# Adding up a norm's eight squares on VectorE, with one column sum on TensorE, in a two-block transformer kernel

## The chip, the cores and the metric

The kernel runs on one core of a Trainium2 chip. The metric is device time in microseconds (us) of one execution. Before the change three runs took 1893.94, 1895.72 and 1896.86 us, so the median is 1895.72 us. The engines of a core are called by their names in the profile: PE is TensorE (its weight loads are PEld), DVE is VectorE, ACT is ScalarE, POOL is GpSimd, SP is SyncE, which here issues most DMAs.

## The reference, cut to what matters

Two transformer blocks for 256 tokens of width 1024, in float32. The first has a SwiGLU feed-forward, two kinds of attention side by side, and a second feed-forward; the second has a long convolution and a gated recurrence side by side, and a layer of small experts chosen by product keys. In the second block 16 more tokens stand ahead. What matters here is the norm, which appears nine times:

```python
def rmsnorm(x, g):
    xf = x.astype(jnp.float32)
    y = xf * lax.rsqrt(jnp.mean(xf * xf, axis=-1, keepdims=True) + EPS)
    return (y * g.astype(jnp.float32)).astype(x.dtype)

h = rmsnorm(x, g_pre_ffn1)                                                # norm 0
x = x + 0.5 * rmsnorm(swiglu(h, w_gu1, w_down1), g_post_ffn1)             # norm 1
h = rmsnorm(x, g_pre_mix)                                                 # norm 2
x = x + rmsnorm(merged @ w_out, g_post_mix)                               # norm 3
h = rmsnorm(x, g_pre_ffn2)                                                # norm 4
x = x + 0.5 * rmsnorm(swiglu(h, w_gu2, w_down2), g_post_ffn2)             # norm 5
# second block: norm 6 ahead of its input products (272 tokens),
# norm 7 ahead of the experts, norm 8 at the end
```

## The kernel before, in words

Activations lie transposed: a tile `x[:, k, :]` holds 128 of the 1024 features on the partitions and the tokens in the free dimension, so KT = 8 tiles (k = 0 to 7) make the width. T is 256 tokens, L is 272, P is 128.

Weights come in chunks of 512 KB, 128 x 1024 float32, through a ring of 6 slots that SP fills. Each chunk is split in two: ACT writes a rounded high half (L601), and POOL (`lo`, L485 to L490) or DVE (`lo`, L1042) writes the low half, the chunk less its high half, to `ring_lo`. A fixed plan says which chunk's low half is whose. A product on TensorE (L1660, L1661, L1662) then takes three matmuls, and it waits for the low half of its chunk.

The work is written out by hand for each engine, in the order in which that engine does it, with semaphores between the engines. No scheduler moves anything. A norm n goes through the engines so:

- ACT squares eight tiles (`squared_in`, L559) into a buffer `squares_at(n)`, in `arena` or `sq`, and counts `sq_ready`. For norms 0, 2 and 4 this goes with the high halves of the scaled input (L581), for norms 1, 3 and 5 it reads products in PSUM, as their tiles are finished.
- PE adds the features up (`sum_of`, L1683 to L1692): the squares' tile is the stationary operand, a column of ones the moving one, so a matmul 128 x 1 gives the sums of 128 tokens. Per tile k there are two (three in norm 6), 16 or 24 a norm, all into the same columns of PSUM bank 6. In float32 each of them goes as two passes, and the trace shows two rows for it.
- ACT takes the root (L565), DVE the reciprocal (`inverse_root`, L983), PE spreads it to all partitions (`spread_rstd`, L1681), and DVE uses it: `keep_rstd` (L990), `residual` (L1007 multiplies, L1012 adds to x) or `norm_in` (L997, L999).

Where `sum_of` stands in TensorE's order differs. For norm 0 it is a block between the first two half products and the third. For norms 1 and 5 it stands at the end of the feed-forward (`second` with `end`), two tiles of it ahead of the last product. For norm 3 it is put between the tiles of the output product, and for norms 7 and 8 behind them. For norms 2, 4 and 6 it is part of `opening` (L1706 to L1733), which begins a product before the norm is known: on high halves of the unscaled input (L1717, L1718), with the sum of tile k behind step k + 1, and last the low halves of the input (L1729). After norms 1, 3 and 5 PE does six small matmuls (`warm_up`, L1704) while it waits.

DVE makes the low halves of the scaled inputs (`scaled_lo`, L1022; `early_low`, L1017), and those of some weights.

## Time and profile before

| | |
|---|---|
| median of three runs | 1895.72 us |
| the profiled execution's own time | 1895.07 us |
| its span, first to last instruction | 1893.2 us |
| mean granted clock of TensorE | 0.984 |
| PE busy | 1840.7 us, 97% of the span |
| DVE, ACT, POOL busy | 1142.9, 852.3, 825.6 us |
| column sums (L1690) on the chain that ended last | 1% of the span |

Busy time says how long an engine had an instruction at work; an engine may be busy and yet nobody waits for it. The chain that ended last is followed back from the last instruction to whatever released it, and so says what the end waited for. The granted clock is 1.00 at TensorE's full 2.4 GHz and 0.50 at its lower level, 1.2 GHz. Times in the timeline count from the start of the span; a row with x3 stands for three instructions of a kind, one after the other, and in brackets is the idle time before it, with what ended it.

### The profile page before, as it was taken

What the parts mean: (1) busy time and instruction counts of PE and PEld (TensorE: products, weight loads), DVE (VectorE), ACT (ScalarE), POOL (GpSimd) and SP (SyncE); (2) the same over time, 40 slices, a digit from 0 to 9 for tenths busy, and PEclk for the clock granted to TensorE, in tenths of its full rate; (3) what the DMA queues carried; (4) which work ended last, traced back from release to release, by engine and by line L of the source; (5) the groups of instructions that cost most, each with busy time, mean ns of one, the idle gap of its engine ahead of it and who ended that gap; (6) DMA issues with size and microseconds to landing.
All of it is one profiled execution on the core that took longest, in us unless ns stands there. A gap on an engine that the chain in (4) does not pass through costs nothing.

```text
span 1893.2 us, 38564 instructions
## 1 busy us (share of the span) xinstructions
PE 1840.7 (97%) x14454; PEld 1768.9 (93%) x14454; DVE 1142.9 (60%) x2121; ACT 852.3 (45%) x1319; POOL 825.6 (44%) x337
## 2 busy tenths in 40 slices
PE   8999999999999999999999999899999999999998
PEld 7999997887899999996998999899999999999998
DVE  4665553566325656656753799989995555544434
ACT  4344542454454434758434455444433333334443
POOL 2666575743284666450003688600004444444442
PEclk8999999999999999999999999999999999999998
DMA  6555443532243555343454455443435555555553
GB/s 242 167 186 182 148 156 112 169 121 68 89 157 132 181 186 186 123 158 101 139 175 159 163 182 185 155 132 125 133 121 182 180 185 182 183 187 182 186 185 104
DMA packets 83906, 297.67 MB, mean 157 GB/s; under 512 B 10244, under 2 KB 12709, under 8 KB 83558
## 3 DMA queue, kind: packets, MB, share of 16 engines
q1 hardware_dynamic: 81376, 290.49, 46.5%
q10 hardware_dynamic: 2438, 5.89, 0.8%
q8 instruction: 65, 1.06, 0.2%
q14 instruction: 27, 0.22, 0.0%
HBM read 295.30 MB, written 1.05 MB: 157 GB/s over the span
## 4 chain that ended last, share of the span: by engine, by line
PE 79%; POOL 9%; issue 5%; DVE 5%; ACT 1%; DMA 0%; POOLq 0%; DVEq 0%; SPq 0%; ACTq 0%
PE ps L1660 21%; PE ps L1662 21%; PE ps L1661 21%; POOL ring_lo L490 9%; PE ps L2165 2%; PE ps L1876 2%; PE ps L1690 1%; DVE ring_lo L1042 1%; PE ps L1842 1%; PE ps L2048 1%; PE ps L1717 1%; PE ps L1718 1%; PE ps L1650 1%; PE ps L1819 1%; PE ps L1924 1%
## 5 line engine op out<-in xcount | busy, mean ns | idle before, releaser
L1662 PE MATMUL ps<-h_hi,ring_lo 128*128 128x256 f32 (+1 forms) x2432 | 688.3, 283 | 0.0
L490 POOL TENSOR_TENSOR ring_lo<-ring,peer_split 128x1024 fp32r<-128x1024 f32 x128 | 315.0, 2461 | 485.0 <-ACT peer_split L601 479.6
L1662 PEld LDWEIGHTS ps<-h_hi,ring_lo 128*128 128x128 f32 x2432 | 462.2, 190 | 0.0
L490 POOL TENSOR_TENSOR ring_lo<-ring,main_hi 128x1024 fp32r<-128x1024 f32 x113 | 283.4, 2508 | 241.8 <-ACT main_hi L601 234.6
L601 ACT ACTIVATE peer_split<-ring 128x1024 fp32r<-128x1024 f32 x256 | 270.1, 1055 | 217.2 <-PE ps L1662 217.1
L490 POOL TENSOR_TENSOR ring_lo<-ring,more_hi 128x1024 fp32r<-128x1024 f32 x87 | 226.1, 2599 | 316.6 <-ACT more_hi L601 312.5
L1660 PE MATMUL ps<-h_hi,peer_split 128*128 128x256 f32 x1024 | 293.0, 286 | 6.6 <-DVE ring_lo L1042 4.5
L1660 PE MATMUL ps<-peer_split 128*128 128x256 f32 x1024 | 289.5, 283 | 0.1
L1662 PE MATMUL ps<-peer_split,ring_lo 128*128 128x256 f32 x1024 | 289.1, 282 | 0.0
L1661 PE MATMUL ps<-h_lo,peer_split 128*128 128x256 f32 x1024 | 288.3, 282 | 0.0
L1661 PE MATMUL ps<-peer_split 128*128 128x256 f32 x1024 | 288.1, 281 | 0.0
L1660 PE MATMUL ps<-h_hi,main_hi 128*128 128x256 f32 (+1 forms) x776 | 224.5, 289 | 2.9 <-ACT arena L894 2.9
L601 ACT ACTIVATE main_hi<-ring 128x1024 fp32r<-128x1024 f32 x159 | 167.5, 1057 | 125.6 <-DMA ring<-in_stream 74.9
L1661 PE MATMUL ps<-h_lo,main_hi 128*128 128x256 f32 (+1 forms) x776 | 219.4, 283 | 0.0
L1660 PEld LDWEIGHTS ps<-h_hi,peer_split 128*128 128x128 f32 x1024 | 194.4, 190 | 8.7 <-issue 5.3
L1661 PEld LDWEIGHTS ps<-h_lo,peer_split 128*128 128x128 f32 x1024 | 194.5, 190 | 0.0
L1661 PEld LDWEIGHTS ps<-peer_split 128*128 128x128 f32 x1024 | 194.5, 190 | 0.0
L1660 PEld LDWEIGHTS ps<-peer_split 128*128 128x128 f32 x1024 | 193.5, 189 | 0.3 <-DVE ring_lo L1042 0.3
L1662 PEld LDWEIGHTS ps<-peer_split,ring_lo 128*128 128x128 f32 x1024 | 193.1, 189 | 0.0
L1660 PE MATMUL ps<-h_hi,more_hi 128*128 128x256 f32 (+1 forms) x552 | 160.6, 291 | 3.7 <-issue 3.4
L1042 DVE TENSOR_TENSOR ring_lo<-ring,peer_split 128x1024 fp32r<-128x1024 f32 x128 | 155.7, 1218 | 8.1 <-ACT peer_split L601 8.1
L1660 PEld LDWEIGHTS ps<-h_hi,main_hi 128*128 128x128 f32 x776 | 148.0, 191 | 11.0 <-issue 6.8
(369 smaller groups left out, 3784.0 us busy)
## 6 DMA issues: line engine op xcount, KB each, us to landing
ring<-in_stream SPq DMA_DIRECT2D x550, 512.0 KB, 3.3
arena<-in_decay ACTq DMA_DIRECT2D x1, 1536.0 KB
x<-in_x SPq DMA_DIRECT2D x4, 256.0 KB, 5.7
arena<-in_keys ACTq DMA_DIRECT2D x1, 1024.0 KB, 5.9
out<-h SPq DMA_DIRECT2D x4, 256.0 KB, 2.3
aux<-in_dft ACTq DMA_DIRECT2D x1, 816.0 KB
aux<-in_idft ACTq DMA_DIRECT2D x1, 768.0 KB
arena<-in_mask ACTq DMA_DIRECT2D x1, 768.0 KB, 5.1
```

Of the source, the lines that this page charges most:

```text
L490: nc.gpsimd.tensor_tensor(ring_lo[:, c % NS, :], ring[:, c % NS, :], hi_part(c).bitcast(F32), ALU.subtract).then_inc(lo_pool, 1)
L601: A(hi_part(c), ring[:, c % NS, :], ACT.Copy).then_inc(hi_ready, 1)
L1042: V.tensor_tensor(ring_lo[:, c % NS, :], ring[:, c % NS, :], hi_part(c).bitcast(F32), ALU.subtract).then_inc(lo_dve, 1)
L1650: ins = M(out, ring[:, c % NS, slot_cols + k * P:slot_cols + (k + 1) * P], rhs(k), start=(k == 0), stop=(k == nk - 1))
L1660: M(out, w_hi, parts[0], start=start, stop=False, skip_group_check=True)
L1661: M(out, w_hi, parts[1], start=False, stop=False, skip_group_check=True)
L1662: return M(out, w_lo, parts[0], start=False, stop=stop, skip_group_check=True)
L1690: ins = M(ps[0:tn, 6, t:t + 1], squares_at(n)[:, k, t0:t0 + tn], ones[:, 0:1], start=(k == 0 and t == 0), stop=(k == KT - 1), skip_group_c ...
L1717: M(out, hi_part(c)[:, k * P:(k + 1) * P], parts(k)[0], start=(k == 0 and begins[m]), stop=False, skip_group_check=True)
L1718: M(out, ring_lo[:, c % NS, k * P:(k + 1) * P], parts(k)[0], start=False, stop=False, skip_group_check=True)
L1876: ins = M(ps[:, b0 + 2 * t + n, 0:w], h_parts[a][:, k, tokens], b[:, n * 512:n * 512 + w], start=(k == 0 and m == 0), stop=(k == KT - 1 an ...
L2165: ins = M(quad_bank(q)[:, m * P:(m + 1) * P], sels[q % 2][0][:, m, :], sels[q % 2][1][:, m, :], start=True, stop=True)
```

## The change

VectorE gets a new step, `add_square(n, k)`: it waits for square k, and from the second addition on for the addition before it, and adds the square to the first tile of the buffer. Seven such additions a norm, 63 in all, count `sq_added`. TensorE's `sum_of` is then called once a norm, waits for the seventh addition, and does two matmuls (three in norm 6) on the first tile, so 19 in place of 152. The additions stand in VectorE's order where the diff shows it: in norm 0 behind its two low halves of weights, in norms 1, 3 and 5 ahead of `residual`, in norms 2 and 4 among the low halves of the input, which are put back by three, in norm 6 ahead of the low halves of the input, with the reciprocal in their middle, in norms 7 and 8 among the additions to x. In norm 6 the sum stands at step 9 of the opening and the spread at step 14, before at step 11. (The first hunk, which declares the semaphore `sq_added`, is left out.)

```diff
--- before
+++ after
@@ -976,13 +977,31 @@
                 ins.then_inc(dve_step, 1)
                 dve.wait_ge(dve_step, steps[0])
 
-            def inverse_root(n, w):
+            def inverse(n, w):
 
                 dve.wait_ge(std_ready, n + 1)
                 for p, c in token_tiles(w):
                     ins = V.reciprocal(rstd_t[0:p, c], root_t[0:p, c])
                 ins.then_inc(rstd_ready, 1)
+
+            def inverse_root(n, w):
+
+                if n != 6:
+                    inverse(n, w)
                 dve.wait_ge(rstd_spread, n + 1)
+
+            def add_square(n, k, w=T):
+
+                dve.wait_ge(sq_ready, KT * n + k + 1)
+                if k > 1:
+                    dve.wait_ge(sq_added, (KT - 1) * n + k - 1)
+                V.tensor_tensor(squares_at(n)[:, 0, 0:w], squares_at(n)[:, 0, 0:w], squares_at(n)[:, k, 0:w], ALU.add).then_inc(sq_added, 1)
+
+            def add_squares(n, after=lambda k: None, w=T):
+
+                for k in range(1, KT):
+                    add_square(n, k, w)
+                    after(k)
 
             def keep_rstd(n):
 
@@ -1050,6 +1069,7 @@
                 scaled_lo(0, k, "g_pre_ffn1")
             lo(0)
             lo(1)
+            add_squares(0)
             keep_rstd(0)
 
             def rope_angles():
@@ -1108,8 +1128,10 @@
                         turn_of(m, i, 2)
 
             ffn(0, START["ffn1"])
+            add_squares(1)
             residual(1)
-            for k in range(KT):
+            add_squares(2, lambda k: scaled_lo(1, k - 3, "g_pre_mix") if k >= 3 else None)
+            for k in range(KT - 3, KT):
                 scaled_lo(1, k, "g_pre_mix")
             keep_rstd(2)
             dve.wait_ge(rope_sin, 2)
@@ -1275,13 +1297,19 @@
                 if n:
                     merged_low(n - 1)
             merged_low(KT - 1)
+            add_squares(3)
             residual(3)
-            for k in range(KT):
+            add_squares(4, lambda k: scaled_lo(2, k - 3, "g_pre_ffn2") if k >= 3 else None)
+            for k in range(KT - 3, KT):
                 scaled_lo(2, k, "g_pre_ffn2")
             keep_rstd(4)
             ffn(1, START["ffn2"])
+            add_squares(5)
             residual(5)
+            add_squares(6, w=L)
             for k in range(KT):
+                if k == KT // 2:
+                    inverse(6, L)
                 early_low(0, k, early_rgx, x[:, k, :], NORMS[6])
             norm_in(6, NORMS[6], lambda k: x[:, k, :], lambda k: h[:, k, :], L)
 
@@ -1438,6 +1466,9 @@
                     lo(START["out2"] + n + 3)
                 dve.wait_ge(chunk_done, START["out2"] + n + 1)
                 V.tensor_tensor(real(x, n), real(x, n), ps[:, n % 4, 0:T], ALU.add).then_inc(x_ready, 1)
+                if n > 1:
+                    add_square(7, n - 1)
+            add_square(7, KT - 1)
             dve.wait_ge(x_ready, 32)
             norm_in(7, NORMS[7], lambda k: real(x, k), lambda k: real(h, k), T)
             input_lo(4)
@@ -1631,6 +1662,13 @@
                 elif n % 2 == 0:
                     dve.wait_ge(chunk_done, N_CHUNKS)
                 V.tensor_tensor(real(x, n), real(x, n), acc(n), ALU.add).then_inc(x_ready, 1)
+                if n == 3:
+                    add_square(8, 1)
+                elif n == 5:
+                    for k in (2, 3, 4):
+                        add_square(8, k)
+            for k in (5, 6, 7):
+                add_square(8, k)
             dve.wait_ge(x_ready, 40)
             norm_in(8, NORMS[8], lambda k: real(x, k), lambda k: real(h, k), T)
 
@@ -1680,16 +1718,15 @@
 
                 return M(out, column.to_broadcast([tn, P]), ident[0:tn, 0:tn], start=True, stop=True)
 
-            def sum_of(n, k, w=T):
-
-                if n and k == 0:
+            def sum_of(n, w=T):
+
+                if n:
                     pe.wait_ge(std_ready, n)
-                pe.wait_ge(sq_ready, KT * n + k + 1)
+                pe.wait_ge(sq_added, (KT - 1) * (n + 1))
                 for t, (t0, tn) in enumerate(LT[0:2] if w == T else LT):
 
-                    ins = M(ps[0:tn, 6, t:t + 1], squares_at(n)[:, k, t0:t0 + tn], ones[:, 0:1], start=(k == 0 and t == 0), stop=(k == KT - 1), skip_group_check=True)
-                if k == KT - 1:
-                    ins.then_inc(ssq_ready, 1)
+                    ins = M(ps[0:tn, 6, t:t + 1], squares_at(n)[:, 0, t0:t0 + tn], ones[:, 0:1], start=(t == 0), stop=True, skip_group_check=True)
+                ins.then_inc(ssq_ready, 1)
 
             def spread_rstd(n, w=T):
 
@@ -1703,7 +1740,7 @@
                 for _ in range(n):
                     M(ps[:, 6, T:T + P], ident, ident, start=True, stop=True)
 
-            def opening(first, outs, begins, parts, hi_sem, lo_sem, seen, n=None, late=(0, 0, 0, 0), w=T, spread_at=None):
+            def opening(first, outs, begins, parts, hi_sem, lo_sem, seen, n=None, late=(0, 0, 0, 0), w=T, sum_at=None, spread_at=None):
 
                 for step in range(KT + max(late)):
                     if step < KT:
@@ -1716,12 +1753,12 @@
                             low(c)
                         M(out, hi_part(c)[:, k * P:(k + 1) * P], parts(k)[0], start=(k == 0 and begins[m]), stop=False, skip_group_check=True)
                         M(out, ring_lo[:, c % NS, k * P:(k + 1) * P], parts(k)[0], start=False, stop=False, skip_group_check=True)
-                    if n is not None and 1 <= step <= KT:
-                        sum_of(n, step - 1, w)
+                    if step == sum_at:
+                        sum_of(n, w)
                     if step == spread_at:
                         spread_rstd(n, w)
-                if n is not None and not max(late):
-                    sum_of(n, KT - 1, w)
+                if n is not None and sum_at is None:
+                    sum_of(n, w)
                 for pair in range(0, len(outs), 2):
                     for k in range(KT):
                         pe.wait_ge(lo_sem, seen + k + 1)
@@ -1761,13 +1798,9 @@
                         ins = product(acc(t), c, t * P, (ffn_act[0][:, buf, :], ffn_act[1][:, buf, :]), begin and t % 2 == 0, end)
                         if end and t % 2 and t < KT - 1:
                             ins.then_inc(y_done, 1)
-                        if end and t == 6:
-                            sum_of(4 * f + 1, 0)
-                            sum_of(4 * f + 1, 1)
                     ins.then_inc(chunk_done, 1)
                     if end:
-                        for k in range(2, KT):
-                            sum_of(4 * f + 1, k)
+                        sum_of(4 * f + 1)
 
                 def turn(m, i=0, step=0):
 
@@ -1779,8 +1812,7 @@
                 if f == 0:
                     half(0, 0, 0)
                     half(0, 0, 1)
-                    for k in range(KT):
-                        sum_of(0, k)
+                    sum_of(0)
                     half(1, 1, 0)
                     spread_rstd(0)
                     half(1, 1, 1)
@@ -1992,11 +2024,7 @@
             opening(START["out1"], [acc(0), acc(1)], (True, False), merged_of, merged_hi, merged_lo, 0)
             for n in range(2, KT):
                 tile(START["out1"] + n, acc(n), merged_of).then_inc(chunk_done, 1)
-                if n % 2 and n > 1:
-                    sum_of(3, n - 3)
-                    sum_of(3, n - 2)
-            for k in range(KT - 2, KT):
-                sum_of(3, k)
+            sum_of(3)
             spread_rstd(3)
             warm_up(6)
             ffn(1, START["ffn2"])
@@ -2004,7 +2032,7 @@
             warm_up(6)
 
             opening(START["rgx"], [in2_bank(m)[:, 0:L] for m in range(4)], (True,) * 4, lambda k: (early_rgx[0][:, k, :], early_rgx[1][:, k, :]),
-                    early_hi, early_lo, 0, 6, (0, 0, KT, KT), L, KT + 3)
+                    early_hi, early_lo, 0, 6, (0, 0, KT, KT), L, KT + 1, KT + 6)
             for n in range(4, RT):
                 if n >= 6:
                     pe.wait_ge(rg_conv, n - 5)
@@ -2096,8 +2124,7 @@
                 tile(START["out2"] + n, ps[:, n % 4, 0:T], merged2_of).then_inc(chunk_done, 1)
 
 
-            for k in range(KT):
-                sum_of(7, k)
+            sum_of(7)
             pe.wait_ge(x_ready, 32)
             spread_rstd(7)
             def key_scores(n):
@@ -2190,8 +2217,7 @@
                     first(NA + m, i, 6)
                     second(NA + m - 1, i=i, step=6)
             second(NK - 1, end=True)
-            for k in range(KT):
-                sum_of(8, k)
+            sum_of(8)
             spread_rstd(8)
 
 
```

Three places show the order. In the first, VectorE's order at the start of the kernel (norm 0): `h_lo` are low halves of the input, `ring_lo` of the weights. Before, and after:

```order
L1022 SCALAR_TENSOR_TENSOR h_lo<-x,cols,h_hi 128x256 x8
L1042 TENSOR_TENSOR ring_lo<-ring,more_hi 128x1024 x2
L983 RECIPROCAL stat<-stat 128x2
L990 COPY rstd_out<-ps 128x256
L1065 TENSOR_TENSOR small<-cols 128x1 x2
```

```order
L1041 SCALAR_TENSOR_TENSOR h_lo<-x,cols,h_hi 128x256 x8
L1061 TENSOR_TENSOR ring_lo<-ring,more_hi 128x1024 x2
L998 TENSOR_TENSOR arena<-arena 128x256 x7
L984 RECIPROCAL stat<-stat 128x2
L1009 COPY rstd_out<-ps 128x256
L1085 TENSOR_TENSOR small<-cols 128x1 x2
```

The seven additions stand as one block between the two low halves of weights and the reciprocal.

The second place is TensorE's order at the end of the first feed-forward (norm 1), from the products of its last tiles to the opening of the next stage. Before, and after:

```order
L1690 MATMUL ps<-square,sq 128x1 x4
L1660 MATMUL ps<-ffn_part,main_hi 128x256
L1661 MATMUL ps<-ffn_part,main_hi 128x256
L1662 MATMUL ps<-ffn_part,ring_lo 128x256
L1690 MATMUL ps<-square,sq 128x1 x12
L1681 MATMUL ps<-square,stat 128x128 x2
L1704 MATMUL ps<-square 128x128 x6
L1717 MATMUL ps<-h_hi,more_hi 128x256
```

```order
L1698 MATMUL ps<-ffn_part,main_hi 128x256
L1699 MATMUL ps<-ffn_part,main_hi 128x256
L1700 MATMUL ps<-ffn_part,ring_lo 128x256
L1728 MATMUL ps<-square,sq 128x1 x2
L1719 MATMUL ps<-square,stat 128x128 x2
L1741 MATMUL ps<-square 128x128 x6
L1754 MATMUL ps<-h_hi,more_hi 128x256
```

Sixteen sums in two pieces became one pair behind the last product.

The third place is TensorE's order in the last steps of the opening behind norm 2. Before, and after:

```order
L1718 MATMUL ps<-h_hi,ring_lo 128x256
L1690 MATMUL ps<-square,arena 128x1 x2
L1717 MATMUL ps<-h_hi,more_hi 128x256
L1718 MATMUL ps<-h_hi,ring_lo 128x256
L1717 MATMUL ps<-h_hi,main_hi 128x256
L1718 MATMUL ps<-h_hi,ring_lo 128x256
L1690 MATMUL ps<-square,arena 128x1 x2
```

```order
L1754 MATMUL ps<-h_hi,main_hi 128x256
L1755 MATMUL ps<-h_hi,ring_lo 128x256
L1754 MATMUL ps<-h_hi,main_hi 128x256
L1755 MATMUL ps<-h_hi,ring_lo 128x256
L1754 MATMUL ps<-h_hi,main_hi 128x256
L1755 MATMUL ps<-h_hi,ring_lo 128x256
L1728 MATMUL ps<-square,arena 128x1 x2
L1766 MATMUL ps<-h_lo,more_hi 128x256 x16
```

The pairs between the steps are gone, and one pair stands ahead of the low halves of h.

## Rows read from the trace of the kernel before

**Rows 1.** The page: the chain that ended last, by engine.

```profile
PE 79%; POOL 9%; issue 5%; DVE 5%; ACT 1%; DMA 0%; POOLq 0%; DVEq 0%; SPq 0%; ACTq 0%
```

**Rows 2.** Line L1690: who waited for it (us, times).

```profile
  ACT stat L565: 30.6, 9
```

**Rows 3.** Timeline, 1142 to 1156: start, us, engine, line, operation [idle <-releaser].

```profile
1142.23 2.41 POOL L490 TENSOR_TENSOR ring_lo<-ring,peer_split 128x1024 fp32r<-128x1024 f32 x1 [0.16 <-POOL ring_lo L490]
1144.80 2.40 POOL L490 TENSOR_TENSOR ring_lo<-ring,peer_split 128x1024 fp32r<-128x1024 f32 x1 [0.16 <-POOL ring_lo L490]
...
1142.27 2.53 DVE L1483 TENSOR_SCALAR arena<-arena 128x256 f32<-128x256 f32 x1
1144.83 2.66 DVE L1484 SCALAR_TENSOR_TENSOR arena<-arena 128x256 f32<-128x256 f32 x1
...
1155.18 0.43 DVE L1488 TENSOR_TENSOR arena<-arena 128x256 f32<-128x256 f32 x1
```

**Rows 4.** Timeline, norm 0.

```profile
12.94 1.23 DVE L1042 TENSOR_TENSOR ring_lo<-ring,more_hi 128x1024 fp32r<-128x1024 f32 x1 [0.95 <-ACT more_hi L601]
15.23 2.41 POOL L490 TENSOR_TENSOR ring_lo<-ring,more_hi 128x1024 fp32r<-128x1024 f32 x1 [13.85 <-ACT more_hi L601]
...
20.27 2.34 POOL L490 TENSOR_TENSOR ring_lo<-ring,main_hi 128x1024 fp32r<-128x1024 f32 x1 [0.17 <-POOL ring_lo L490]
19.36 3.95 PE L1690 MATMUL ps<-square,arena 128*128 128x1 f32 x32
```

**Rows 5.** Windows: stretch, us; busy us of PE, PEld, DVE, ACT, POOL; clock, DMA.

```profile
23.20:29.30 6.10, 6.10 (x30) 6.10 (x31) 0.17 (x1) 1.55 (x2) 0.00 (x0) 0.50 0.53 131
1029.40:1034.50 5.10, 5.10 (x45) 5.10 (x45) 0.00 (x0) 0.00 (x0) 2.20 (x1) 1.00 0.00 0
```

**Rows 6.** Timeline, norm 1.

```profile
217.01 2.38 POOL L490 TENSOR_TENSOR ring_lo<-ring,more_hi 128x1024 fp32r<-128x1024 f32 x1 [1.79 <-ACT more_hi L601]
219.92 2.35 POOL L490 TENSOR_TENSOR ring_lo<-ring,main_hi 128x1024 fp32r<-128x1024 f32 x1 [0.53 <-ACT main_hi L601]
222.41 0.26 ACT L565 ACTIVATE stat<-ps,small 128x2 f32<-128x2 f32 x1 [1.18 <-PE ps L1690]
222.92 0.71 PE L1681 MATMUL ps<-square,stat 128*128 128x128 f32 x4 [0.55 <-DVE stat L983]
```

**Rows 7.** Windows and timeline, openings of norms 2 and 4.

```profile
229.20:238.00 8.80, 8.80 (x78) 8.80 (x78) 3.19 (x9) 3.13 (x9) 0.00 (x0) 1.00 0.01 2
571.00:579.50 8.50, 8.50 (x76) 8.50 (x75) 3.28 (x9) 1.61 (x5) 0.00 (x0) 1.00 0.01 2
230.09 0.50 PE L1690 MATMUL ps<-square,arena 128*128 128x1 f32 x4
```

**Rows 8.** Timeline, norm 3.

```profile
556.89 7.32 POOL L490 TENSOR_TENSOR ring_lo<-ring,more_hi 128x1024 fp32r<-128x1024 f32 x3
564.30 0.26 ACT L565 ACTIVATE stat<-ps,small 128x2 f32<-128x2 f32 x1 [0.29 <-PE ps L1690]
```

**Rows 9.** Timeline, norm 5.

```profile
767.11 2.35 POOL L490 TENSOR_TENSOR ring_lo<-ring,main_hi 128x1024 fp32r<-128x1024 f32 x1 [0.62 <-ACT main_hi L601]
769.61 0.26 ACT L565 ACTIVATE stat<-ps,small 128x2 f32<-128x2 f32 x1 [1.18 <-PE ps L1690]
```

**Rows 10.** Timeline, norms 6, 7 and 8.

```profile
777.16 0.63 PE L1690 MATMUL ps<-square,sq 128*128 128x1 f32 x6
1014.86 2.41 POOL L490 TENSOR_TENSOR ring_lo<-ring,more_hi 128x1024 fp32r<-128x1024 f32 x1 [183.05 <-ACT more_hi L601]
1021.73 0.26 ACT L565 ACTIVATE stat<-ps,small 128x2 f32<-128x2 f32 x1 [1.66 <-PE ps L1690]
1878.66 2.89 DVE L1633 TENSOR_TENSOR x<-x,ps 128x256 f32<-128x256 f32 x8 [1.08 <-PE ps L1662]
1886.06 1.22 PE L1681 MATMUL ps<-square,stat 128*128 128x128 f32 x4 [0.62 <-DVE stat L983]
```

**Rows 11.** Timeline, POOL behind norm 7.

```profile
1028.14 3.45 POOL L490 TENSOR_TENSOR ring_lo<-ring,main_hi 128x1024 fp32r<-128x1024 f32 x1 [3.34 <-ACT main_hi L601]
```

More of the change, by code:

```diff
@@ L325, in build @@
         act_step = sem("act_step")
-        sq_ready, ssq_ready, std_ready = sem("sq_ready"), sem("ssq_ready"), sem("std_ready")
+        sq_ready, sq_added = sem("sq_ready"), sem("sq_added")
+        ssq_ready, std_ready = sem("ssq_ready"), sem("std_ready")
         rstd_ready, rstd_spread = sem("rstd_ready"), sem("rstd_spread")
```

## Prediction

> **What bounds the kernel now.** I read the chain of waits first: 79% of the span hangs on TensorE and 9% on POOL's subtractions that make the low halves of the weights [rows 1]. So time is won where TensorE's queue gets shorter, and lost where TensorE waits for a chain on another engine. The view of the column sums' line [rows 2] names who waited for them: nobody but ScalarE's root, 30.6 us in 9 times. That is all that this step can hold; the question is what takes its place. The change puts seven VectorE additions per norm there, with both inputs in SBUF. So the third view is how such an instruction goes beside POOL, which also reads SBUF [rows 3], and then, norm by norm, what POOL does in the stretch in which the additions fall [rows 4 to 10].
>
> **The price of one addition.** With POOL idle, a 128x256 VectorE addition between SBUF buffers takes 0.43 us (1155.18) [rows 3]; the gap to a step that waits for it is 0.03 (from 1142.27 + 2.53 to 1144.83), so linked additions stand 0.46 apart. With POOL busy it is another thing: the VectorE step issued at 1142.27, while POOL's subtraction of 1142.23 runs to 1144.64, ends at 1144.80, and at that moment POOL's next subtraction begins; the step of 1144.83 ends at 1147.49, again 0.29 behind POOL (1147.20) [rows 3]. The rows that follow there, left out, go on like this: five VectorE steps, each waiting for the one before, and five subtractions, one by one. I read two things from it: an addition issued while POOL works ends some 0.29 us after POOL, and a subtraction of POOL that stands ready goes ahead in the gap between two linked additions. An addition that meets POOL thus costs up to 2.6 us instead of 0.46. The Trainium skill, "SBUF — State Buffer", section "Who interferes with whom", says the same as a rule: VectorE with two SBUF inputs and GpSimd share one pair of ports as an exclusive lock, and the loser blocks for a whole instruction; by that rule the sum below holds, without it the second rival's time. The trace agrees with the rule: both steps of 1142 last until POOL has ended [rows 3].
>
> **The change, norm by norm**, against the profiled execution (1895.07 us, 0.65 below the median of 1895.72). "Late" is the time of what the rest of the norm waits for, against before.
>
> Norm 0. The squares are there at about 14.13, after VectorE's second low half (12.94 + 1.23 = 14.17) [rows 4]. Three additions run to 15.4. Then POOL's subtractions, three of them from 15.23 to 22.61 [rows 4], alternate with additions 4 to 6, and the last ends at about 24.0. Two column sums (4 passes at the low clock, about 0.9) make 24.95; before, 32 passes went from 19.36 to 23.31 [rows 4]. So 1.65 late. The 24 products that follow run at the low clock until 29.3, 30 in 6.1 us where 45 take 5.1 at the full one [rows 5]; the change starts them later into the same stretch, so the spread and the last products fall behind its end and gain 0.8 back: **+0.9**.
>
> Norm 1. The first addition is asked for during POOL's subtraction of 217.01 to 219.39 and ends at 219.68; the second at 220.13; POOL's next, ready at 219.92 [rows 6], goes ahead and runs to 222.5; additions 3 to 7 end at 222.8 + 4 x 0.46 = 224.66. Column sums at the low clock, because TensorE has stood idle for some 5 us: 225.65. Before, the root started at 222.41: 3.3 late, and the spread at the low clock takes 0.5 more (0.71 here [rows 6], 1.22 at the low clock of the end [rows 10]): **+3.8**.
>
> Norm 2. POOL does nothing here (0.00) [rows 7]. In the opening eight sums of four passes go, each holding TensorE for some 0.44 us (0.50, of which the next matmul overlaps a little) [rows 7], and one stays at 0.37; the additions fit between the low halves of h. 8 x 0.44 - 0.37: **-3.2**.
>
> Norm 3. TensorE's last tiles end earlier, as the sums between them are gone, and so do the last squares; but POOL works without a break from 556.89 to 564.21 [rows 8] and on, so the last two additions come each behind a subtraction and push the next one by 0.46: the seventh ends at about 565.1. Column sums at 566.1 against a root that began at 564.30 [rows 8]: 1.85 late, and 0.35 for a spread at the low clock: **+2.2**.
>
> Norm 4. As norm 2; POOL 0.00 [rows 7]: **-3.2**.
>
> Norm 5. As norm 1: POOL's next subtraction comes at 767.11 [rows 9], and goes ahead after the second addition, at 767.23. Additions 3 to 7 end at 771.74, the column sums at 772.7, the root before began at 769.61 [rows 9]. The spread was slow there already: **+3.1**.
>
> Norm 6. Eight triples of sums of 0.56 (0.63 less the overlap) [rows 10] leave the opening, one stays: 3.9 less. The spread is put three steps later (3 x 4 matmuls x 0.12 = 1.5) and the reciprocal now stands among low halves (0.5). **-1.9**; the other 2 us of the opening are waited off at POOL's next low half.
>
> Norm 7. Additions 1 to 4 are free. POOL's subtractions run end to end from 1014.86 [rows 10], and additions 5, 6 and 7 get in behind one each, 2.41 + 0.29 apart: 1017.6, 1020.2, 1022.9; the column sums end at 1023.85, where before the root began at 1021.73 [rows 10]: **+2.15**.
>
> Norm 8. POOL is idle. Eight residual additions (2.89) and seven of squares (7 x 0.46) follow 1878.66, to 1884.8; sums at the low clock 0.8, root and reciprocal 0.6, so the spread begins at 1886.2, where before it began at 1886.06 [rows 10]: **+0.1**.
>
> Sum: +0.9 + 3.8 - 3.2 + 2.2 - 3.2 + 3.1 - 1.9 + 2.15 + 0.1 = +3.95, so 1895.07 + 3.95 = **1899.0 us**. Most of the removed 30 us is thus lost again: three norms win 8.3 us, where POOL is silent; the others lose 12.25, all but 0.1 of it where it isn't.
>
> **What I could not read.** Whether POOL really takes each gap behind an addition that waits on the addition before it. From below: the additions keep the ports, as a run of unlinked VectorE steps did beside which one subtraction took 3.45 us [rows 11] instead of 2.40. From above: every gap is taken, as in rows 3. I take the upper end, for the additions are linked like the steps there.
>
> **The rivals.**
>
> *The additions keep the ports once they have them.* For: they come with a gap of 0.04 us only [rows 3]. Against: so do the steps at 1142. Then a norm loses only the wait for the first addition, and TensorE gets back sooner and stays at the full clock: norm 0 -5.3 (four passes right behind the products of 19.36 [rows 4], 0.5 and 0.3 until they count, end at 20.2, 3.1 sooner; and 24 products at 0.113 in place of 0.203 us give 2.2), norm 1 +0.7, 3 -0.9, 5 +0.6, 7 -0.4, 8 0; with -8.3 from 2, 4 and 6: -13.7, so **1881.4**. Chance 0.18.
>
> *The additions are not held at all* (POOL's instruction and VectorE's overlap for this form). Nothing in rows 3 speaks for it. Norm 0 -5.3, 1 -0.7, 3 -1.5, 5 -0.7, 7 -0.6, 2, 4 and 6 -8.3: -17, so **1878**. Chance 0.10.
>
> *The clock falls* (the other side). TensorE now stands idle for 4 to 6 us ahead of the spread in norms 1 and 3, and six warm-up matmuls follow. At the low clock (0.50) 30 matmuls took 6.1 us, at the full one 45 took 5.1 [rows 5]: an opening that begins in such a stretch loses 30 x (0.203 - 0.113) = 2.7. It decides from the point where the fall outlasts the warm-up matmuls; then norms 2 and 4 lose 2.7 each of what they won: 1899.0 + 5.4 = **1904.4**. For: even the column sums of norm 0, with TensorE busy, were followed by 6.1 us at 0.50 [rows 5]. Against: the openings after norms 1 and 3 stand at 1.00 (229.2 to 238, 571 to 579.5) [rows 7]. Chance 0.22.
>
> That the change doesn't do what it says is not among them: TensorE's queue shows one pair of sums per norm, VectorE's seven additions.
>
> **How the numbers follow.** A difference of 0.2% (3.8 us) is about what a measurement of this kernel can tell from no change: 1891.9 to 1899.5. The forecast has chance 0.50; its own range is 1895 to 1902, so 0.30 of it lies within 0.2% and 0.20 above. The first two rivals are faster (0.28), the third is slower (0.22). Together: faster 0.28, same 0.30, slower 0.42. The range goes from the first rival's 1881 to the third's with a little over, 1906; outside lie the second (0.10) and the tails (below 0.1).
>
> **What would show it.** Right, if in the profile after: VectorE's additions of norms 1, 5 and 7 show two or three of seven lasting 2 us and more, those of norms 2, 4 and 6 all 0.4; the root comes later than before by 3 us in norms 1 and 5 and by 2 in 3 and 7, and earlier by 3 in norms 2 and 4; POOL's subtractions in norm 0 start one by one behind additions. Wrong, if the seven additions stand as one block of 3.2 us beside POOL (first or second rival), or the granted clock is 0.50 in the openings behind norms 1 and 3 (third).

## The result and the profile after

The change made the kernel slower: 1903.85 us, the median of six runs (1901.8 to 1907.14), against 1895.12 for the kernel before (six runs, 1892.6 to 1897.15). The ratio is 1.0047, with a 95% interval of 1.0034 to 1.0060, so +8.7 us. The profiled execution took 1901.8 us with a span of 1899.4, where the one before had 1893.2; the mean granted clock fell from 0.984 to 0.978.

The chain that ended last, by engine, of the changed kernel:

```profile
PE 75%; POOL 9%; DVE 6%; issue 5%; ACT 2%; DMA 1%; ACTq 0%; POOLq 0%; SPq 0%; DVEq 0%
```

TensorE's share fell from 79% [rows 1] to 75%, VectorE's rose from 5% to 6%. The next view is that of the column sums' line (L1728 now) and then of the additions' line (L998): an instruction's count with the shortest, median and longest time in ns, then, under the first, what TensorE waited for ahead of it and who waited for it.

```profile
L1728 PE MATMUL ps<-square,sq x26: 164/344/353, 225.6 to 1891.2; 128*128 128x1 f32 x24, 128*16 128x1 f32 x2
...
  DVE sq L998: 26.6, 6
  DVE arena L998: 7.1, 2
...
  ACT stat L566: 35.2, 9
```

```profile
L998 DVE TENSOR_TENSOR sq<-sq x42: 418/430/2440, 218.1 to 1890.3; 128x256 f32<-128x256 f32 x35, 128x272 f32<-128x272 f32 x7
L998 DVE TENSOR_TENSOR arena<-arena x21: 417/423/2441, 14.6 to 577.6; 128x256 f32<-128x256 f32 x21
```

The column sums went as they should, from 304 passes to 38. But ScalarE's root, which waited for them 30.6 us in nine norms [rows 2], now waits 35.2 us: 33.7 us of waiting for additions (26.6 + 7.1) took the place of the sums. Most additions take 0.42 us; 17 of the 63 take longer than 0.6 us, the longest 2.44, about as long as a subtraction of POOL.

Norm 1 shows how. POOL's two subtractions, then VectorE, ScalarE's root, and TensorE's sums, spread, warm-up and the first matmul of the opening:

```profile
217.61 2.39 POOL L491 TENSOR_TENSOR ring_lo<-ring,more_hi 128x1024 fp32r<-128x1024 f32 x1 [1.79 <-ACT more_hi L602]
220.51 2.50 POOL L491 TENSOR_TENSOR ring_lo<-ring,main_hi 128x1024 fp32r<-128x1024 f32 x1 [0.51 <-ACT main_hi L602]
```

```profile
218.10 7.30 DVE L998 TENSOR_TENSOR sq<-sq 128x256 f32<-128x256 f32 x7 [1.77 <-ACT sq L560]
```

```profile
226.58 0.26 ACT L566 ACTIVATE stat<-ps,small 128x2 f32<-128x2 f32 x1 [4.87 <-PE ps L1728]
```

```profile
225.55 0.99 PE L1728 MATMUL ps<-square,sq 128*128 128x1 f32 x4 [6.05 <-DVE sq L998]
227.09 1.23 PE L1719 MATMUL ps<-square,stat 128*128 128x128 f32 x4 [0.55 <-DVE stat L984]
228.11 2.77 PE L1741 MATMUL ps<-square 128*128 128x128 f32 x12
230.53 0.56 PE L1754 MATMUL ps<-h_hi,more_hi 128*128 128x256 f32 x1
```

The seven additions took 7.30 us. The first ran until POOL's subtraction of 217.61 had ended; the second was short; POOL's next subtraction began at 220.51, in front of the third, which ended at 223.29; four short ones followed. TensorE stood idle for 6.05 us ahead of its column sum, and its spread took 1.23 us in place of 0.71 [rows 6]. The root began at 226.58, before at 222.41 [rows 6].

Norm 6 shows what the prediction had not seen. POOL's subtraction, and VectorE's low halves of the input (L1036) and copy of the spread (L1016):

```profile
785.47 2.51 POOL L491 TENSOR_TENSOR ring_lo<-ring,main_hi 128x1024 fp32r<-128x1024 f32 x1 [7.26 <-ACT main_hi L602]
```

```profile
783.08 1.73 DVE L1036 SCALAR_TENSOR_TENSOR early_rgx_lo<-x,cols,early_rgx_hi 128x272 fp32r<-128x272 f32 x4
784.86 3.83 DVE L1036 SCALAR_TENSOR_TENSOR early_rgx_lo<-x,cols,early_rgx_hi 128x272 fp32r<-128x272 f32 x4
788.62 0.43 DVE L1016 COPY rstd_out<-ps 128x272 f32<-128x272 f32 x1
```

Four low halves take 1.73 us when POOL is idle and 3.83 when it begins a subtraction among them. The additions themselves were not held, but they put the last low halves behind 785.47, and the copy stood in VectorE's order behind them. Before, all eight were done long before POOL's next subtraction, which began at 785.11:

```profile
776.70 3.38 DVE L1017 SCALAR_TENSOR_TENSOR early_rgx_lo<-x,cols,early_rgx_hi 128x272 fp32r<-128x272 f32 x8
```

Last the clock: stretches with their length, busy us (and matmuls recorded, the first number in brackets), and the granted clock, after the five engines. They are, in this order, the warm-up behind norm 1 with the first 2.3 us of the opening, the opening's rest, the first 24 products behind the opening of norm 7, and the start of that opening:

```profile
228.00:232.80 4.80, 4.80 (x24) 4.80 (x24) 4.45 (x14) 4.80 (x13) 2.39 (x1) 0.50 0.00 0
232.80:239.40 6.60, 6.60 (x58) 6.60 (x57) 6.39 (x18) 2.79 (x8) 0.00 (x0) 1.00 0.00 0
...
1046.60:1052.00 5.40, 5.40 (x25) 5.40 (x26) 0.00 (x0) 2.33 (x3) 5.08 (x3) 0.50 0.36 140
1028.80:1034.90 6.10, 6.10 (x28) 6.10 (x29) 4.88 (x14) 3.60 (x8) 2.43 (x1) 0.50 0.00 1
```

The opening behind norm 1 begins at 0.50 and stays there until 232.8, for ten of its matmuls; TensorE was idle 6.05 us ahead of the sum there. The products at 1046.6 to 1052 took 5.4 us at 0.50. In the kernel before, these are the last matmuls at 0.50 behind norm 1 (its opening begins at 226.25), the start of the opening behind norm 7, and the same 24 products, done at 1.00:

```profile
223.90:227.30 3.40, 3.00 (x15) 2.70 (x14) 3.40 (x11) 3.40 (x9) 1.42 (x1) 0.50 0.00 0
1024.40:1029.40 5.00, 4.97 (x23) 4.97 (x24) 4.95 (x14) 3.67 (x8) 1.66 (x2) 0.50 0.00 0
...
1041.20:1044.30 3.10, 3.10 (x26) 3.10 (x27) 0.00 (x0) 2.35 (x3) 2.94 (x2) 1.00 0.70 280
```

ScalarE does the same 1319 instructions in the same order in both kernels, so one can take the end of the same instruction in both timelines and read how late the changed kernel is ("lag") at each point:

| instruction of ScalarE | before | after | lag | its step here | forecast |
|---|---|---|---|---|---|
| first activation behind norm 0 | 31.32 | 32.05 | +0.7 | norm 0: +0.7 | +0.9 |
| root of norm 1 | 222.67 | 226.84 | +4.2 | norm 1: +3.4 | +3.8 |
| first copy behind the opening of norm 2 | 240.31 | 242.04 | +1.7 | norm 2: -2.4 | -3.2 |
| high half of a weight ahead of norm 3's squares | 543.74 | 542.52 | -1.2 | (between: -2.9) | |
| root of norm 3 | 564.56 | 566.77 | +2.2 | norm 3: +3.4 | +2.2 |
| root of norm 4 | 579.78 | 579.05 | -0.7 | norm 4: -2.9 | -3.2 |
| root of norm 5 | 769.88 | 772.63 | +2.8 | norm 5: +3.5 | +3.1 |
| first high half behind norm 6 | 787.61 | 790.04 | +2.4 | norm 6: -0.3 | -1.9 |
| square in norm 7 | 1004.86 | 1006.98 | +2.1 | (between: -0.3) | |
| root of norm 7 | 1021.99 | 1026.13 | +4.1 | norm 7: +2.0 | +2.15 |
| copies behind the opening of norm 7 | 1044.72 | 1052.50 | +7.8 | behind it: +3.6 | none |
| root of norm 8 | 1885.73 | 1891.74 | +6.0 | between: -1.6, norm 8: -0.2 | norm 8: +0.1 |

The steps of the norms, with the one behind norm 7, come to +10.9 in these two executions, and the stretches that the change does not touch to -4.9. The largest part of that, -2.6 between the instructions that end at 391.47 and 503.99 before, is chance: there the lag moved by +3.1, -3.0, +3.1, +3.1, 0.0, -4.2, +2.9, -3.0, +3.1 and +0.2 in the profiles of the ten experiments below. In the five where it moved by about +3, TensorE stood at 0.50 for 13.7 us without a break from about 440 on, in the kernel before for 3.4. The first row is no surer: in the four kernels below that leave norm 0 as it was, the lag there is -0.5 to -1.8. A single profile is not to be trusted to 3 us of its end; the medians are better.

### The profile page after: what moved, and what is told of

Same layout as the page of the kernel before. It is cut to its first block, busy times and chain, and to the rows that moved or that the text cites. A ratio compares the mean times of both kernels' runs of the same rounds, so it can differ in the third digit from the quotient of the medians.

```text
span 1899.4 us, 38149 instructions
## 1 busy us (share of the span) xinstructions
PE 1815.3 (96%) x14188; PEld 1742.7 (92%) x14188; DVE 1195.2 (63%) x2184; ACT 852.0 (45%) x1319; POOL 826.4 (44%) x337
## 4 chain that ended last, share of the span: by engine, by line
PE 75%; POOL 9%; DVE 6%; issue 5%; ACT 2%; DMA 1%; ACTq 0%; POOLq 0%; SPq 0%; DVEq 0%
PE ps L1698 21%; PE ps L1700 21%; PE ps L1699 20%; POOL ring_lo L491 9%; PE ps L2192 2%; PE ps L1908 2%; DVE ring_lo L1061 1%; PE ps L1874 1%; PE ps L2076 1%; DMA ring<-in_stream 1%; DVE sq L998 1%; PE ps L1754 1%; PE ps L1755 1%; PE ps L1688 1%; PE ps L1851 1%
```

## The experiments

Each kernel was run beside the kernel before on the same chip. The theory at the start: the additions cost because POOL's subtractions hold ports that they need (this is called "ports" below), and TensorE's idle time behind that costs again through its clock. All kernels come from one text in which a set says which norms have additions; the others keep their sums on TensorE as before:

```diff
+ADDED = (2, 4)
...
             def add_square(n, k, w=T):
 
+                if n not in ADDED:
+                    return
...
             def sum_of(n, w=T):
 
+                if n not in ADDED:
+                    return
```

**Norms 2 and 4 alone** (`ADDED = (2, 4)`).

> The additions only in norms 2 and 4, where POOL is idle; the other seven norms as in the kernel before. Theory (VectorE's additions cost only where POOL's subtractions hold the SBUF ports): both openings get shorter by what the lag of the profiles shows, 2.4 and 2.95 us, so 1895.1 - 5.4 = 1889.7 us, and all fourteen additions last 0.42 us. Rival (the clock: an opening without column sums between its steps does not end sooner, or TensorE falls to 0.50 in it): no gain, 1895 us or more.

Measured: 1888.79 us against 1893.57, ratio 0.9975 [0.9963, 0.9986], so -4.8 us. All fourteen additions are short, on their line:

```profile
L1014 DVE TENSOR_TENSOR arena<-arena x14: 414/420/427, 227.6 to 572.5; 128x256 f32<-128x256 f32 x14
```

Where POOL is silent the change does what it is for. In the profile the lag moves by -3.1 in each of the two norms, 0.7 more in norm 2 and 0.2 more in norm 4 than in the full change, where held additions stand ahead of them.

**Norms 1, 3 and 5 alone** (`ADDED = (1, 3, 5)`).

> The additions only in norms 1, 3 and 5, where POOL subtracts. Theory (ports): each root comes 3.3 to 3.6 us later, 1895.1 + 10.4 = 1905.5 us, and the stretches at clock 0.50 behind these norms get longer, since TensorE stands idle 5 us. Rival (these norms' delay is taken up by the next stage's waits for weights, as the lag curve between 250 and 500 us seems to say): 1898 to 1901 us.

Measured: 1903.5 us against 1893.57, ratio 1.0051 [1.0034, 1.0067], +9.9 us, the theory's number and not the rival's. The same line:

```profile
L1014 DVE TENSOR_TENSOR sq<-sq x21: 425/677/2581, 217.0 to 777.2; 128x256 f32<-128x256 f32 x21
```

**Norms 0 and 7 alone, and norms 6 and 8 alone** (`ADDED = (0, 7)` and `(6, 8)`).

> The additions only in norms 0 and 7; the others as before. Theory (ports, and the clock behind an idle TensorE): the root of norm 0 comes 1.7 us late and 0.6 of it stays, that of norm 7 comes 2.1 late, and the low clock behind norm 7 adds 1 to 3.6 more: 1893.6 + 3 to 6, so 1897 to 1900 us. Rival (the waits behind norm 7, where weights are late anyway, take it up): 1894 to 1895 us.

> The additions only in norms 6 and 8; the others as before. Theory (in norm 6 the opening gets 3.4 us shorter, but the additions push VectorE's low halves into POOL's subtraction, where one is held 2.4 us, and the use of the root with it): 0 to -0.5 in norm 6, 0 to -1 in norm 8, so 1892 to 1893.6 us. Rival (the prediction's own step, that the norm 6 gains): 1891.6 us or less, with no low half of the input over 1 us long.

Measured: norms 0 and 7 1897.61 against 1894.19, ratio 1.0025 [1.0012, 1.0038], +3.4 us, as the theory had it; norms 6 and 8 1895.25 against 1894.19, ratio 1.0006 [0.9994, 1.0017], no difference that can be told, but not the gain that the prediction had for norm 6. A low half of the input is held there as in the full change:

```profile
L1052 DVE SCALAR_TENSOR_TENSOR early_rgx_lo<-x,cols,early_rgx_hi x8: 470/495/2603, 774.6 to 779.7; 128x272 fp32r<-128x272 f32 x8
```

The four groups together give -4.8 + 9.9 + 3.4 + 1.1 = +9.6 us; the whole change was measured at +8.7.

**One operand in PSUM.** The same additions in the same places, but in five norms with a partner that doesn't lie in SBUF:

```diff
-                A(squares_at(n)[:, k, 0:w], src, ACT.Square).then_inc(sq_ready, 1)
+                A(sum_bank(n) if k == 0 and n in VIA_PSUM else squares_at(n)[:, k, 0:w], src, ACT.Square).then_inc(sq_ready, 1)
...
+                if n in VIA_PSUM:
+                    V.tensor_tensor(sum_bank(n) if k < KT - 1 else squares_at(n)[:, 0, 0:w], sum_bank(n), squares_at(n)[:, k, 0:w], ALU.add).then_inc(sq_added, 1)
+                    return
```

with `VIA_PSUM = (0, 1, 3, 5, 7)`.

> All nine norms with additions, but in norms 0, 1, 3, 5 and 7 ScalarE writes the first square to PSUM and VectorE adds up there, the last addition writing to SBUF: each addition then has one input in SBUF and not two. Theory (ports): no addition of these norms lasts over 0.6 us, POOL's subtractions are not interrupted, the root of norm 0 comes at about 20.5 instead of 25.1, those of norms 1, 3, 5, 7 within 1 us of before; 1903.9 less 5 in norm 0, 4 in 1, 4 in 3, 4 in 5, 3 to 6 in 7: 1882 to 1885 us. Rival (the chain of linked additions behind the last square, with TensorE idle, is what costs, ports or not): the roots stay 2 us and more late, 1898 us and above.

Measured: 1885.92 us against 1893.57, ratio 0.9963 [0.9949, 0.9977], so -7.7 us (0.9 us above the range that was expected), some 16 us less than the change, with the same number of additions, waits and column sums. Its additions by line, and then POOL, VectorE and the root in norm 0:

```profile
L1012 DVE TENSOR_TENSOR ps<-ps,sq x24: 423/432/433, 213.1 to 1008.6; 128x256 f32<-128x256 f32 x24
L1012 DVE TENSOR_TENSOR ps<-ps,arena x6: 426/433/433, 14.2 to 16.8; 128x256 f32<-128x256 f32 x6
L1012 DVE TENSOR_TENSOR sq<-ps,sq x4: 424/425/425, 216.3 to 1010.1; 128x256 f32<-128x256 f32 x4
```

```profile
15.31 2.40 POOL L502 TENSOR_TENSOR ring_lo<-ring,more_hi 128x1024 fp32r<-128x1024 f32 x1 [13.93 <-ACT more_hi L613]
17.79 2.39 POOL L502 TENSOR_TENSOR ring_lo<-ring,main_hi 128x1024 fp32r<-128x1024 f32 x1
```

```profile
14.16 3.11 DVE L1012 TENSOR_TENSOR ps<-ps,arena 128x256 f32<-128x256 f32 x6
17.38 0.42 DVE L1012 TENSOR_TENSOR arena<-ps,arena 128x256 f32<-128x256 f32 x1
```

```profile
19.98 0.26 ACT L577 ACTIVATE stat<-ps,small 128x2 f32<-128x2 f32 x1 [1.98 <-PE ps L1761]
```

No addition is over 0.44 us, and they run right across POOL's subtraction of 15.31 to 17.71. The root of norm 0 begins at 19.98, before the change at 23.35. This is the trial of the ports: nothing else that the additions wait for was taken away, only the second SBUF operand. Six additions of a norm write to PSUM too, but the last one still writes to SBUF, and it was not held either (third line, 0.42 us): in norm 1 it ran from 216.28 to 216.71, while POOL subtracted from 215.45 to 217.79. So it is the second input and not the output.

**Fill for the idle TensorE.** The change with 20 small matmuls in norms 1, 3, 5 and 7:

```diff
             def sum_of(n, w=T):
...
                 if n:
                     pe.wait_ge(std_ready, n)
+                if n in FILL:
+                    warm_up(FILL[n])
```

> The changed kernel with 20 more of the small matmuls on TensorE in norms 1, 3, 5 and 7, ahead of the wait for the additions, so that TensorE does not stand idle; additions as in the change. Theory (ports set the root's time, the idle TensorE's clock adds to it): the additions last as long as in the change and the roots come as late, but the openings behind begin at clock 1.00; 2 us in norms 1 and 5, 1 in 3 and 4 to 6 behind norm 7 (its low stretch and the one at 1045 to 1052) come back: 1894 to 1898 us. Rival (the low clock costs nothing that counts, as TensorE waits there anyway): 1903 us as in the change.

Measured: 1896.59 us against 1893.57, ratio 1.0023 [1.0010, 1.0035], +3.0 us where the change has +8.7. The additions are still held (the line's longest is 2.46 us), and the lag grows in norms 1, 5 and 7 by 3.1, 2.9 and 1.6, nearly as in the change; in norm 3 it grows by 1.3 where the change has 3.4. So of the 8.7 us, the fill gave back 5.7 by the medians (4.5 by the two ratios); the two intervals just touch, so the size is rough. The mean granted clock of its runs is 0.982 to 0.989, that of the change's 0.978 to 0.981, and that of the kernel before 0.981 to 0.986 beside them: the fill keeps the clock on the whole above what it was before the change, so what it gave back need not all be clock that the change had lost. The same products as above:

```profile
1043.60:1046.70 3.10, 3.10 (x26) 3.10 (x27) 0.00 (x0) 2.39 (x3) 2.94 (x2) 1.00 0.69 273
```

They are back at 1.00, 3.1 us for 24 products.

**Is the fill a gain of its own?** The kernel before, with 6 more small matmuls behind the last column sum of the same norms:

```diff
                 if k == KT - 1:
                     ins.then_inc(ssq_ready, 1)
+                    if n in FILL:
+                        for _ in range(FILL[n]):
+                            M(ps[:, 5, 0:P], ident, ident, start=True, stop=True)
```

> The kernel before, all column sums on TensorE, with 6 more of the small matmuls behind the last column sum of norms 1, 3, 5 and 7, ahead of the spread. Theory (fill pays only where TensorE stands idle for microseconds, as it does while VectorE adds): here it is idle 0.55 to 0.7 us, 6 matmuls take about 1.3 us, so each spread comes 0.6 us later and the clock gives little back: 1893 to 1897 us, not faster than before. Rival (the fill gain of the other kernels is a gain on the clock that this kernel could have had as well): 1889 us or less.

Measured: 1893.03 us against 1892.67, ratio 0.9999 [0.9988, 1.0009]. No gain: 6 matmuls here do not pay by themselves. (It is 6 against 20, and the kernel before has no idle time for 20, so this is not quite the same trial.)

**Norm 6 mended.** With PSUM, and the low halves of norm 6 put among its additions (`low_6(k)` is the call of `early_low` that stood in the loop):

```diff
-            add_squares(6, w=L)
-            for k in range(KT):
-                if k == KT // 2:
-                    inverse(6, L)
-                early_low(0, k, early_rgx, x[:, k, :], NORMS[6])
+            add_squares(6, lambda k: low_6(k - 3) if k >= 3 else None, L)
+            low_6(5)
+            inverse(6, L)
+            low_6(6)
+            low_6(7)
```

> As the run with additions in PSUM, and in norm 6 the additions and the low halves of the input take turns (three additions, then one of each), so that VectorE has done all low halves but one or two before POOL's subtraction begins. Theory (ports in norm 6): no low half of the input is held over 1 us, the first product input behind norm 6 comes 2 us sooner, 1885.9 - 2 = 1884 us. Rival (the next limit behind norm 6 is POOL's next low half of a weight, as the prediction had it): 1885.9 us.

Measured: 1885.54 us against 1894.19, ratio 0.9959 [0.9944, 0.9973]; without this edit it was 0.9963. The hold is gone, the time is not:

```profile
774.08 0.88 DVE L1052 SCALAR_TENSOR_TENSOR early_rgx_lo<-x,cols,early_rgx_hi 128x272 fp32r<-128x272 f32 x2
776.97 0.44 DVE L1032 COPY rstd_out<-ps 128x272 f32<-128x272 f32 x1 [2.01 <-PE ps L1738]
```

The low halves end at 774.96, and then VectorE waits 2.01 us for TensorE's spread, which stands at step 14 of the opening. The time came out as the rival had it, but for another reason: what comes next is TensorE's spread, not POOL's low half.

**The best, by these findings**: the last kernel with fill, 6 matmuls in norms 1, 3, 5 and 7 (`FILL = {1: 6, 3: 6, 5: 6, 7: 6}`).

> As the kernel with PSUM and the turns in norm 6, with 6 more small matmuls ahead of the wait for the additions in norms 1, 3, 5 and 7, where TensorE still stands idle about 2 us. Theory (its clock falls in the idle stretch and costs in what follows): 1 to 3 us less than that kernel, 1881 to 1883 us. Rival (short idle stretches are not followed by a low clock, or the fill matmuls delay the column sum): no difference, 1884 us or more.

Measured: 1879.87 us against 1894.19, ratio 0.9934 [0.9913, 0.9954], -14.3 us by the medians and -12.5 by the ratio. That is the best median of the study. It lies 5.7 us below the kernel without fill, more than the 1 to 3 expected; the two intervals overlap, so how much of the 5.7 is chance of six and twelve runs is open.

**The spread of norm 6 sooner** (step 11 instead of 14, that is `KT + 3` for `KT + 6` in its opening).

> As the kernel with PSUM, turns in norm 6 and fill, and in norm 6 TensorE spreads the root three steps sooner in the opening (at step 11, where the kernel before had it, and not 14). Theory (with the hold by POOL gone, VectorE waited 2.0 us for TensorE's spread, which stood behind steps it did not need): the copy of the spread comes 1.5 to 2 us sooner, 1879.9 - 1.7 = 1878.2 us. Rival (the next limit is POOL's low half behind the opening): no difference, 1879.9 us.

Measured: 1882.64 us against 1892.67, ratio 0.9939 [0.9922, 0.9956]: no difference to 0.9934 that these runs can tell. In the timeline the wait is gone:

```profile
775.25 0.44 DVE L1032 COPY rstd_out<-ps 128x272 f32<-128x272 f32 x1 [0.50 <-PE ps L1738]
```

and the lag between the root of norm 5 and the first high half behind norm 6 improves by 2.4 us, where the kernel without this edit has 0.7. So the step gains 1.7 us locally, as expected; whether it is kept to the end stays open, as six runs of each spread by 7 to 10 us.

## Why the prediction was right, and where not

The forecast was slower or the same at 1899.0, with a range of 1881 to 1906; measured was slower, 1903.85. The direction and the mechanism of the held additions were right, the size of the likeliest case was not: +3.95 us was forecast and +8.7 came, outside that case's own 1895 to 1902. The whole range held it only because it reached to the third rival's 1904.4, and that rival came near for the wrong reason, as shown below under the clock.

*The price of one addition.* Right. An addition that meets POOL lasts until POOL ends, and a subtraction that stands ready goes ahead in the gap between two linked ones; in norm 1 it came out as written, addition by addition, and a held one ended 0.28 us behind POOL. That it is the second SBUF operand is shown by the run with PSUM. The rivals in which additions keep the ports or aren't held fall with it: they had 1881.4 and 1878. (The kernel with PSUM, in which no addition is held, went to 1885.9.) One of the two rows that the price was read from was no witness for two operands: the step of 1142.27 [rows 3] is a TENSOR_SCALAR with a single input, it was held all the same, for 2.53 us, and ended 0.16 us behind POOL and not 0.29. So additions with one SBUF input go free here, but not every VectorE instruction with one does. The Trainium skill's rule on the shared ports ("SBUF — State Buffer", "Who interferes with whom": two SBUF inputs contend, one, outside VectorE's 2-port modes, does not) agrees with the additions of both kernels, 2.44 us against 0.43 beside the same subtractions.

*Norms 1, 3, 5 and 7* were forecast at +3.8, +2.2, +3.1 and +2.15 and came at +3.4, +3.4, +3.5 and +2.0, norm 0 at +0.7 for +0.9, norm 4 at -2.9 for -3.2. Right but for norm 3, 1.2 us short: there two additions were to be held, and all seven were, for 0.64 to 2.44 us. In norm 7 only one of the three held ones lasted over 2 us, the other two 1.8 and 1.5.

*Norm 6, -1.9,* is a step that failed: it came at -0.3, and the run with norms 6 and 8 alone shows no gain. The additions were costed against POOL one by one, but not what they push: VectorE's low halves, which have two SBUF inputs too, went past the start of POOL's subtraction, and one of them took 2.6 us. Nor was that all. With the hold gone (the turns in norm 6) the step is still only -0.5, because VectorE then waits 2.01 us for the spread at step 14; with the spread back at step 11 (the last run, which has fill too) it is -2.4. Every instruction behind an inserted one has to be set against POOL and TensorE again, not only the inserted ones.

*The clock* is the term that was mis-sized. The sum had 0.5 and 0.35 us for two slow spreads and a little for slow column sums; the run with fill gave back 4.5 to 5.7 us of the 8.7. The third rival had the mechanism, with chance 0.22, but not the size: it had 2.7 us lost in each of the openings of norms 2 and 4. Behind norm 1 ten matmuls of the opening were done at 0.50, and norm 2 won 2.4 where it wins 3.1 with no held additions ahead; behind norm 3 the opening was at 1.00 but for its first 0.2 us, and norm 4 won 2.9. So that the measured time lies 0.6 us from 1904.4 is luck. The argument against it, that these openings stand at 1.00 [rows 7], rested on windows that begin 3 us behind the start of the openings: behind norm 1 the kernel before is at 0.50 until 227.3.

Behind norm 7 no case had a loss, and this profile has +3.6. TensorE was idle for 4.51 us ahead of the sum, and 24 products were done at 0.50 in 5.4 us instead of 3.1 at 1.00:

```profile
1024.85 0.98 PE L1728 MATMUL ps<-square,sq 128*128 128x1 f32 x4 [4.51 <-DVE sq L998]
```

How much of it the change causes stays open. The opening there was at 0.50 before the change too, for 5.0 us where it is 6.1 now; in the run with norms 0 and 7 alone TensorE is idle for the same 4.51 us ahead of the same sum, and the lag behind it moved by +0.5; and in the kernel with turns in norm 6, where no addition is held, it moved by +3.1. The runs thus show that keeping the clock up is worth some 5 us, and not where each of them falls.

*The gain in norms 2 and 4* was forecast at 6.4 together and measured alone at 4.8, with an interval of 2.6 to 7.0; by the lag in that profile it is 6.2. The price of a removed column sum was right.

The roots' wait of 30.6 us for the sums was thus not won: it became one of 35.2 us for additions and sums. What was won, some 5 to 6 us in the openings of norms 2 and 4, was lost again to additions behind POOL and, behind them, to the clock.

## What to carry to other kernels

Before a sum is moved to VectorE, see for the very stretch what GpSimd does there: here an addition of two SBUF tiles beside a running subtraction of 2.4 us took up to 2.4 us and not 0.42, a chain of linked additions let GpSimd in at a gap whenever a subtraction stood ready, and what stood behind the chain on VectorE was pushed into the next one. Giving such additions one operand in PSUM took their contention away (1.0047 became 0.9963). And where an engine's work is moved to another, what TensorE does in the time it saved is to be priced too: idle for 6 us in norm 1, it went on at half its clock for 7 us, where it was 3.4 before, and 80 matmuls that compute nothing gave back about as much, 4.5 to 5.7 us, as the change won in the two norms where it paid, 4.8.

## What was not expected of the hardware

- The linked additions stand 0.53 us apart and not 0.46: 0.10 us lie between them where the steps of [rows 3] have 0.03; six in PSUM took 3.11 us, 6 x 0.43 + 5 x 0.10. Each addition waits for two semaphores where those steps wait for one, which may be why; it wasn't tried.
- Executions of one kernel differ by several us in stretches that no edit touches; between 391 and 504 us the lag moved by -4.2 to +3.1 us, and with it where the granted clock is low. A local gain of 1.7 us was seen in the timeline and could not be seen in the medians of six runs.
